# Expert row tiles of 512, 256 and 128 rows, handed to the group with most unplaced tokens

**Trace summary.** The page is one execution under the profiler, slowest core; times in us unless marked ns, Lnnn a source line. Parts: engine busy times, 40 slices in busy tenths (PEclk is TensorE's granted clock), DMA queues, the critical chain, the costliest instruction groups (busy, mean ns, idle before and its releaser), DMA issues.

```text
span 2952.1 us, 52798 instructions; the slowest of 8 cores (2924.8 to 2952.1 us)
## 1 busy us (share of the span) xinstructions
PE 2498.9 (85%) x17857; PEld 1312.1 (44%) x17857; DVE 1556.5 (53%) x2952; ACT 1243.5 (42%) x1769; POOL 936.1 (32%) x1165
## 2 busy tenths in 40 slices
PE   4788888879999589996778987987899995899967
PEld 3455545434444334442345554554444442444423
DVE  3676755553545523333756677455535464233356
ACT  5466656652123412222545665665421243222243
POOL 4444445521111222212434445544210112322131
PEclk9899989989999699998989999999999997999989
DMA  7444546426342366557443444332363424766473
GB/s 158 55 55 55 62 55 72 69 27 121 58 47 47 119 199 206 195 170 172 100 109 55 69 69 69 56 57 48 35 130 55 38 61 142 208 199 207 138 185 128
DMA packets 212353, 302.80 MB, mean 103 GB/s; under 512 B 154992, under 2 KB 163712, under 8 KB 203392
## 3 DMA queue, kind: packets, MB, share of 16 engines
q0 software_dynamic: 179008, 215.53, 40.3%
q1 hardware_dynamic: 33088, 83.90, 7.9%
HBM read 340.57 MB, written 104.96 MB: 151 GB/s over the span
## 4 chain that ended last, share of the span: by engine, by line
PE 67%; DVE 12%; issue 8%; DMA 6%; ACT 3%; POOL 2%; DVEq 0%; ACTq 0%; POOLq 0%; SPq 0%
PE PSa L680 11%; PE PSa L1154 10%; PE PSa L1497 7%; PE PSa L1475 7%; PE PSa L1480 6%; PE PSa L1159 5%; PE PSa L874 3%; PE PSa L1577 3%; DMA wsl<-w_branch 3%; PE PSa L827 2%; PE PSa L816 2%; PE PSa L1170 2%; PE PSa L881 2%; DVE PR L635 2%; PE PSa L590 1%
## 5 line engine op out<-in xcount | busy, mean ns | idle before, releaser
L680 PE MATMUL PSa<-wsl,hT 128*128 128x384 bf16 x2048 | 435.8, 345 | 45.1 <-DVE x_sb L696 13.0
L1154 PE MATMUL PSa<-hT,wsl 128*128 128x512 bf16 x1536 | 366.6, 382 | 18.1 <-DMA wsl<-w_branch 16.4
L1186 ACT ACTIVATE TB<-PSa 128x512 bf16<-128x512 f32 x192 | 114.7, 597 | 451.2 <-PE PSa L1154 446.1
L850 ACT ACTIVATE x_sb<-PSa 128x1024 bf16<-128x1024 f32 x224 | 226.8, 1026 | 146.5 <-PE PSa L827 109.6
L680 PEld LDWEIGHTS PSa<-wsl,hT 128*128 128x128 bf16 x2048 | 180.0, 102 | 198.8 <-issue 129.7
L843 ACT ACTIVATE x_sb<-PSa 128x1024 bf16<-128x1024 f32 x224 | 226.2, 1024 | 85.4 <-PE PSa L816 84.2
L1154 PEld LDWEIGHTS PSa<-hT,wsl 128*128 128x128 bf16 x1536 | 150.3, 98 | 203.2 <-issue 26.0
L694 DVE COPY TFa<-PSa 128x256 f32<-128x256 f32 x256 | 107.9, 422 | 249.9 <-PE PSa L680 249.6
L1522 DVE TENSOR_TENSOR TFa<-TFa,PSa 128x512 f32<-128x512 f32 x112 | 77.1, 688 | 284.2 <-PE PSa L1480 277.0
L1497 PE MATMUL PSa<-R,yT 128*128 128x512 bf16 x896 | 198.1, 382 | 5.1 <-DVE yT L1525 3.8
L1159 PE MATMUL PSa<-yT,wsl 128*128 128x512 bf16 x768 | 198.4, 381 | 0.0
(11 more groups left out here) (263 smaller groups left out, 4598.0 us busy)
## 6 DMA issues: line engine op xcount, KB each, us to landing
wgu_s<-moe_w_gu POOLq DMA_DIRECT2D x16, 2048.0 KB, 18.4
wsl<-w_in POOLq DMA_DIRECT2D x96, 256.0 KB, 5.2
y_s<-PR SPq DMA_DIRECT2D x38, 512.0 KB
x_sb<-x SPq DMA_DIRECT2D x8, 2048.0 KB, 10.6
wdn_s<-moe_w_dn POOLq DMA_DIRECT2D x16, 1024.0 KB, 23.5
y_s<-yT SPq DMA_DIRECT2D x18, 512.0 KB, 3.6
h_s<-yT SPq DMA_DIRECT2D x32, 256.0 KB, 2.3
x_s<-x_sb SPq DMA_DIRECT2D x4, 2048.0 KB, 7.3
```

Of the source, the lines that this page charges most:

```text
L680: ins = e.matmul(bk[:, 0:384], hT[:, k, tsl(t)], wv[:, k, 0:384], start=(k == 0), stop=(k == 7))
L850: e.activation(P, PSa[:, b0:b0 + 2, :].rearrange("p b c -> p (b c)"), AF.Exp, scale=0.125).then_inc(*e_act.up(li, u, i))
L1154: ins = e.matmul(pb[bg], wv[:, k, :], hT[:, k, qsl(q)], start=(k == 0), stop=(k == 7))
```

**Timings so far.**

| | us |
|---|---|
| median of 3 runs (lowest, highest) | 2960.27 (2959.59, 2962.73) |
| the profiled execution's own time | 2953.8 |
| span of its slowest core (core 0) | 2952.1 |
| spans of the eight cores | 2924.8 to 2952.1 |
| core 0: busy PE, VectorE, ScalarE, GpSimd | 2498.9, 1556.5, 1243.5, 936.1 |

**Computes.**

```python
def hierarchical_moe(h, w_rg, b_rg, w_re, b_re, w_gate, w_up, w_down):
    g_prob = softmax(h @ w_rg + b_rg)
    gp, gi = lax.top_k(g_prob, 1)                 # one group of 4 per token
    e_logit = (h @ w_re + b_re).reshape(T, 4, 4)
    e_sel = take_along_axis(e_logit, gi)          # the 4 experts of that group
    ew, ei = lax.top_k(softmax(e_sel), 2)
    weight = gp * ew / sum(ew)
    act = silu(h @ w_gate[e]) * (h @ w_up[e])     # D_EXPERT = 256
    y = sum over e of (act * combine[e]) @ w_down[e]
```

**Modification.** The tiles have 4, 4, 4, 4, 2, 2 and 1 blocks of 128 rows: 2688 sorted rows in place of 3584, 21 blocks in place of 28, and still 7 tiles. No group has a fixed place. In turn each tile goes to the group with the most tokens not yet placed. VectorE works this out in 7 rounds, and then the shift between a token's rank in its group and its sorted row. All loops over rows of a tile become shorter with it; each tile still loads the weights of 4 experts.

Three edits go along. The first gate/up load is issued as soon as `widx` is known, ahead of the one-hot work and the gathers. The down weights of tiles 1 to 6 are issued four at once at the tile's first step. `widx` is computed before the one-hot comparison and not behind it.

```diff
-NJ = 7
+SEG = (4, 4, 4, 4, 2, 2, 1)
+NJ = len(SEG)
+BASE = [sum(SEG[:j]) for j in range(NJ)]
+NR = sum(SEG)
...
+            e.tensor_reduce(group_size, pb[3][:, 64:128].rearrange("p (t c) -> p c t", c=4), AX.X, ALU.add).then_inc(*r_dve.up(li, "size"))
             e.tensor_copy(PX[0][:, 8:24, :], total).then_inc(*r_dve.up(li, "scan", 0))
...
+            for j in range(NJ):
+                e.wait_ge(*r_dve.at(li, "left", j))
+                e.tensor_reduce(seg_least[:, j:j + 1], seg_left[:, j], AX.X, ALU.min).then_inc(*r_dve.up(li, "least", j))
+                if j < 4:
...
+                if j < NJ - 1:
+                    e.wait_ge(*r_dve.at(li, "least", j))
+                    smaller = SEG[j + 1] == 2 and SEG[j] == 4
+                    e.scalar_tensor_tensor(seg_raw if smaller else seg_left[:, j + 1], seg_left[:, j], seg_least[:, j:j + 1], seg_left[:, j], ALU.is_equal, ALU.add).then_inc(*r_dve.up(li, "raw" if smaller else "left", j + 1))
...
+            e.tensor_tensor(seg_in, upto.unsqueeze(2).to_broadcast([128, NT, NJ, 4]), seg_from.unsqueeze(1).to_broadcast([128, NT, NJ, 4]), ALU.is_gt).then_inc(*r_dve.up(li, "in"))
...
+            e.tensor_tensor(seg_in, seg_in, seg_shift.unsqueeze(1).to_broadcast([128, NT, NJ, 4]), ALU.mult).then_inc(*r_dve.up(li, "moved"))
...
+            e.tensor_reduce(shift, seg_in.rearrange("p t j g -> p t (j g)"), AX.X, ALU.max).then_inc(*r_dve.up(li, "place"))
...
         def expert_pool(e, li):
             combine_parts_pool(e, li)
+            e.wait_ge(*conv.at(li, 7, 1))
+            e.wait_ge(*r_mm.at(li))
+            e.wait_ge(*r_dve.at(li, "widx"))
+            gate_up_pool(e, li, 0)
             token_pool(e, li)
...
-            for n in range(3):
-                if n == 2:
-                    e.wait_ge(*hs_load[3].at(li, 0))
+            for n in range(1, 3):
                 gate_up_pool(e, li, n)
...
-                    e.wait_ge(*ed_mm.at(li, j - 1, 3, 1))
-                down_pool(e, li, n)
+                    e.wait_ge(*ed_mm.at(li, j - 1, SEG[j - 1] - 1, 1))
+                    for e4 in range(4):
+                        down_pool(e, li, n + e4)
+                if j == 0:
+                    down_pool(e, li, n)
...
         def expert_pe(e, li):
             sorted_pe(e, li, 0)
             for j in range(NJ):
+                rows = 128 * SEG[j]
...
-                            ins = e.matmul(pb[2 * fc], wv[:, k, fc * 128:(fc + 1) * 128], hTs[j % 2][:, k, :], start=(k == 0), stop=(k == 7))
+                            ins = e.matmul(pb[2 * fc][:, 0:rows], wv[:, k, fc * 128:(fc + 1) * 128], hTs[j % 2][:, k, 0:rows], start=(k == 0), stop=(k == 7))
```

More of the change, by code:

```diff
@@ L1323, in route_dve @@
-            e.wait_ge(*r_dve.at(li, "scan", 4))
             upto = PX[0][:, 8:24, :]
[L1325 to L1335, removed]
@@ new lines, in route_dve @@
+            e.wait_ge(*r_dve.at(li, "not"))
+            e.tensor_tensor(seg_own, seg_not, group_no.unsqueeze(1).to_broadcast([128, NJ, 4]), ALU.mult).then_inc(*r_dve.up(li, "others"))
+            e.wait_ge(*r_dve.at(li, "used"))
+            e.scalar_tensor_tensor(seg_from, seg_not, BIG, seg_used, ALU.mult, ALU.add).then_inc(*r_dve.up(li, "from"))
+            e.tensor_tensor(seg_shift, seg_row.unsqueeze(2).to_broadcast([128, NJ, 4]), seg_used, ALU.subtract).then_inc(*r_dve.up(li, "shift"))
+            e.wait_ge(*r_dve.at(li, "from"))
@@ L1342, in route_dve @@
+            e.tensor_reduce(shift, seg_in.rearrange("p t j g -> p t (j g)"), AX.X, ALU.max).then_inc(*r_dve.up(li, "place"))
+            e.wait_ge(*r_dve.at(li, "place"))
+            e.scalar_tensor_tensor(pos_u[:], shift, -1.0, rpos[:], ALU.add, ALU.add).then_inc(*r_dve.up(li, "pos"))
             e.wait_ge(*r_dve.at(li, "pos"))
@@ L1381, in sorted_pool @@
                 e.wait_ge(*ct_mm.at(li, j - 1))
-            for tt in range(4):
-                e.indirect_dma_start(out=hs_f[:, tt, :], out_offset=None, in_=h_s, in_offset=bass.IndirectOffsetOnAxis(ap=row_of[:, 4 * j + tt:4 * j + tt + 1], axis=0)).then_inc(*hs_load[tt].dma(li, j))
+            for tt in range(SEG[j]):
+                e.indirect_dma_start(out=hs_f[:, tt, :], out_offset=None, in_=h_s, in_offset=bass.IndirectOffsetOnAxis(ap=row_of[:, BASE[j] + tt:BASE[j] + tt + 1], axis=0)).then_inc(*hs_load[tt].dma(li, j))
         def gate_up_pool(e, li, n):
@@ L1433, in expert_sp @@
             for j in range(NJ):
-                for tt in range(4):
-                    ix = 4 * j + tt
+                for tt in range(SEG[j]):
+                    ix = BASE[j] + tt
                     e.wait_ge(*y_ev.at(li, j, tt, 1))
-                    e.dma_start(out=y_s[512 * j + 128 * tt:512 * j + 128 * (tt + 1)], in_=YS[ix % 3]).then_inc(*y_store[ix % 3].dma(li, ix))
+                    e.dma_start(out=y_s[128 * ix:128 * (ix + 1)], in_=YS[ix % 3]).then_inc(*y_store[ix % 3].dma(li, ix))
         def sorted_pe(e, li, j):
             if j >= 2:
-                e.wait_ge(*y_ev.at(li, j - 2, 3, 1))
-            for tt in range(4):
+                e.wait_ge(*y_ev.at(li, j - 2, SEG[j - 2] - 1, 1))
+            for tt in range(SEG[j]):
                 e.wait_ge(*hs_load[tt].at(li, j))
```

120 lines of the change are left out of this document (70 added, 50 removed).

**Predicted.** TensorE, through the columns it streams, was taken to bound the expert tiles. Core 0: 2953.8 - 159 - 10 + 4 + 4 + 17 = 2810, with 6.5 for the median 2816 us; range 2795 to 2848.

**Effect.** The kernel now needs 4.5% less time.

The changed kernel takes 2827.55 us (median of 4 runs, 2824.81 to 2834.78), 0.9554 of the kernel before, 95% interval 0.9529 to 0.9578. The forecast was 2816, range 2795 to 2848. The profiled execution took 2825.69 us.

The account below looks back on a forecast made before the run.

Parts of the forecast that it names:

- rows of tiles 4 to 6: Expert stage: tiles 4 to 6 take 59.5 us in place of 139.0, 79.5 a layer, 159 in both.
- stalls for DMA in them: Small tiles, tightest at tile 6's down weights: 2 us a layer of stalls, +4; bounds 0 and 14.
- routing, first load: Routing chain grows 3.3 us, less 1.2 for the early first weight load: 2.1 a layer, +4.
- tile 1's gathers: Tile 1 on core 0, nearly full after the change, gathers faster: 5 us a layer, -10; bounds 0 and -16.
- tail, to the first addition: Behind the experts: gathers of y_s queue behind three loads and land at 26.5 us, not 18; +17.
- Columns are the price: TensorE's streamed columns set tile cost: 256-row steps 3.7 us; steps above 4 us would refute it.
- Rival (e): 128-row steps: TensorE waits for weights in its array, or VectorE and ScalarE hand over later; 2822 us, chance 0.06.
- no wait above 2 us: Sign of being right: no wait of L1500 or L1531 for a weight load above 2 us.
- Rival (a): Last tiles bound by DMA: 14.4 MB at 250 GB/s, 14 us a layer more, 2840 us; chance 0.20.
- credit of 1.2 us for the early first load: First expert step on core 0: half of its 2.31 us wait for weights is saved by the earlier load.
- rival (b): Tail: gathers of y_s don't stand behind the three loads, tail not longer; 2799 us, chance 0.10.
- The last 6.5 us: Added to core 0's sum of 2810 us to go from the profiled execution (2953.8) to the median (2960.27).

Follow-up runs that it names:

- no_small_w: Changed kernel with every gate/up and down weight load of tiles 4, 5 and 6 replaced by a 16 KB load; 2816.78 us, 0.9521 of before.
- gu_late: Changed kernel with its first gate/up load back at its old place, behind the gathers of tile 0; 2835.19 us, 0.9598 of before.
- rows_own_b: Kernel before, but empty rows gather the token with their own partition's number instead of token 0; 2948.62 us, 0.9982 of before.
- g_first: Changed kernel with the two loads of w_ple_gate issued behind the first six gathers of y_s instead of ahead; 2819.04 us, 0.9526 of before.
- tail_best: Changed kernel with p, w_ple and w_ple_gate's first half issued early, its second half behind the sixth gather of y_s; 2812.26 us, 0.9501 of before.
- groups A and B: Groups of runs, each on one chip: A ran the changed kernel (2827.55 us), B among others no_small_w and g_first.
- C and D: Groups of runs, each on one chip: C among others rows_own_b and gu_late, D among others the changed kernel again (2824.93 us) and tail_best.

**Why the prediction was right, and where it missed.**

Core 0, both layers together. "Measured" is the difference of the two profiled executions; the first two rows split it by no_small_w's 61.2 us.

| term | predicted | measured |
|---|---|---|
| rows of tiles 4 to 6 | -159 | -155.6 |
| stalls for DMA in them | +4 (0 to 28) | +11.8 |
| routing, first load | +4 | +4.4 |
| tile 1's gathers | -10 | -10.2 |
| tail, to the first addition | +17 | +20.0 |
| not in the sum: tile 3 turns a smaller tile | | -3.3 |
| not in the sum: start, rest (by difference) | | +4.9 |
| core 0's span | -144 | -128.0 |

- **Columns are the price.** Right. Eight products of 256 columns run 1.04 us, and a step is 3.81; 3.7 had been summed. Tiles at 24.0, 24.0 and 13.2 against 23.2, 23.0 and 13.3: my 0.15 us of waits in a step was 0.25, and a tile's down products follow a wait for ScalarE of 0.6 to 1.1 us.
- **Rival (e), 128-row products.** Eight of them run 0.61 to 0.62 us, seven gaps of 55 ns and one duration, and a step on core 4 is 2.05 (1268.95 to 1271.01), less than the 2.2 forecast. By the Trainium skill, TensorE: Matmul & The Clock Gate, section Back-to-back issue gap, it would be some 81 ns a pair; the trace does not bear that out. The rival's second half, VectorE and ScalarE handing over later than summed, did come on cores 0 to 3: on core 0 two steps of tile 6 take 3.80 and 4.75 us (1274.80 to 1283.34) in place of 2.05. It was sized at 0.8 us a step, and the rival was given 0.06.
- **Stalls** are the term that was mis-sized, 4 us where 11.8 were measured. I had worked tile 6's down weights to land at about 10 us, when they were needed at 9.8. On core 4 its steps end 8.3 us after the start (1268.95 to 1277.2) and the down products wait until 12.65.
  The issue was right, the last load at 4.6 us; the landing wasn't: 8.1 us from that issue to the product, where I had left 5.4. I took the loads to have the engines for themselves. In the 4 us of their issue the engines had a share of 0.35 (the same loads start as slowly in core 0's tile 2: 0.55 from 1132 to 1137), and in the next 7 us they moved 297 GB/s at 0.97, where tile 2's loads reach 395. What holds them stays open. The wait is 3.0 us longer than the 1.3 us that stand there without weight traffic, and the lower clock behind it costs 1.7 more. So the sign "no wait above 2 us" failed: on cores 4 to 7 L1531 waited 3.0 to 5.8 us in tile 6.
  And the sum had no term for the late hand-over on cores 0 to 3. I had said that steps above 4 us would mean that columns aren't the price; no_small_w shows otherwise, the steps are their columns once the traffic is gone. Rival (a) had the place right and the size wrong: nowhere did L1500 wait for `wgu_s`.
- **Routing** grew by 3.4 us (9.0 against 5.6), forecast 3.3. The credit of 1.2 us for the early first load was for the wrong reason: gu_late gives it at most 0.5. The sum came out by luck: from the first low one-hot to the first turn of tile 0, core 0 takes 10.4 and 9.0 us in its two layers, where it took 11.4 and 10.9, and no term had that.
- **Tile 1's gathers.** Right in size (5.7 and 4.5 us on core 0, 5 forecast), and the cause is shown by rows_own_b. That TensorE's waits in that turning would be under 3 us in sum was wrong: a wait of 4.29 us, put down to ScalarE, stands there now.
- **Tail.** Right in mechanism: 27.8 us against 26.5 forecast. g_first shows that the gathers queued behind the loads, so rival (b) is out.
- **The last 6.5 us** for the median were 1.9 this time; that hid some 5 us of the miss, by luck.
- **The range.** The bounds that I listed for it, -3 and -6 below, +3, +10 and +13 above, add up to 2807 to 2842 and not to 2800 to 2835. The stated range holds both.

**What to carry to other kernels.**

- Smaller tiles shorten the compute but not the weights: before a tile is cut, divide its bytes by its new length, and look at which buffer frees last. Here buffers that were free earlier elsewhere were worth as much as a smaller tile, within what these runs can tell: 256 to 128 rows brought 9 us by the medians and 12 by the mean of the cores, moving four loads 12 and 8.
- What hid behind a long tile comes out when the tile gets short. Put the loads needed last behind the gathers needed first, and check what the next consumer waits for: g_first kept 5 of 12 us, and tail_best, which moved only the half needed later, kept 8.6 a layer.
- Padding rows that all read one address are slow to gather; give each its own.

**What the runs showed of the hardware.**

- Gathers of 430 empty rows of one address held the DMA engines at a share of 0.94 with 93 GB/s; with own addresses they moved 327 GB/s at 1.06.
- While four down loads ran together, VectorE and ScalarE started 1.3 us late on products that had ended by the page's model (steps of 128 rows grew by up to 5 us), on one half of the chip's cores only: cores 0 to 3 in groups A and B, 4 to 7 in C and D. It vanishes without the traffic and with the loads spread out, and in the 512-row tiles the same four loads leave the hand-over at 0.1 us. Whether TensorE's results or its signals are held up stays open, and so does why one half is spared.
- After a wait of 4.4 us TensorE's next 16 products took 5.30 us in place of 3.61, at a granted clock of 0.66 (mean of 1282 to 1287).
